# Local attention scores on 64 rows, with the transposed keys stored once

## The edit

The transposed keys of both key heads are kept once, 64 rows each, in columns 512 to 639 of `qks`; the values move to column 640 and a block has 832 columns in place of 960. One copy of 640 columns takes the place of three. A score matmul takes 64 rows of queries and keys, rows 0 to 63 for the first key head and 64 to 127 for the second; the mask matmuls keep their 128 rows.

```diff
--- before.py
+++ after.py
@@ -23,7 +23,7 @@
 NW = 42
 WS = 98
 NPAD = 15 + S + 35
-QKV = 960
+QKV = 832
 NX = 5
 NXR = 9
 WDC = [(0, 8), (8, 16), (16, 22)]
@@ -168,7 +168,7 @@
     qrot = [view(E0 + 13 + k, BF16, 512) for k in range(2)]
     krot = [view(E0 + 15 + 0.25 * k, BF16, P) for k in range(2)]
     tht = [view(E0 + 15.5 + 2 * k, F32, 512) for k in range(2)]
-    qks = [view(E0 + 19.5 + 1.875 * k, BF16, QKV) for k in range(2)]
+    qks = [view(E0 + 19.5 + 1.625 * k, BF16, QKV) for k in range(2)]
     bpad = view(E0 + 23.25, BF16, 1792)
     memT = view(195.625, BF16, KC, MEM)
 
@@ -465,9 +465,8 @@
             for h2 in range(2):
                 bk = mix.take(s_exp, 8 * n + 2 * pp + h2 + 1)
                 at["sc", n, pp, h2] = bk
-                q = qkv[:, n % 3, pp * P:(pp + 1) * P]
-                k0 = 512 + h2 * P
-                pe.matmul(bk[:, 0:w1].rearrange("p (a b) -> p a b", b=P), q, qkv[:, 0:len(kb), k0:k0 + P], start=True, stop=False)
+                r = slice(64 * h2, 64 * h2 + 64)
+                pe.matmul(bk[:, 0:w1].rearrange("p (a b) -> p a b", b=P), qkv[r, n % 3, pp * P:(pp + 1) * P], qkv[r, 0:len(kb), 512:640], start=True, stop=False)
                 side = [(s_, k) for s_, k in kb if k != 1]
                 for s_, k in side:
                     i = pe.matmul(bk[:, s_ * P:(s_ + 1) * P], ident[:], mask[:, k * P:(k + 1) * P], start=False, stop=(s_, k) == side[-1])
@@ -497,7 +496,7 @@
             pairs = [(s_, h2) for s_, _ in kb for h2 in range(2)]
             for x, (s_, h2) in enumerate(pairs):
                 pt = PTt[s_][:, 4 * h2:4 * h2 + 4, :] if n < NLP else PTd[:, 3 * h2 + s_:3 * h2 + s_ + 19:6, :]
-                i = pe.matmul(o, qkv[:, s_, 768 + 64 * h2:768 + 64 * h2 + P], pt,
+                i = pe.matmul(o, qkv[:, s_, 640 + 64 * h2:640 + 64 * h2 + P], pt,
                               start=(x == 0), stop=(x == len(pairs) - 1))
             i.then_inc(s_pv, 1)
 
@@ -774,9 +773,7 @@
             wact.wait_ge(d_qst[n % 2], 16 * (n // 2))
             pst = bank[5][:].bitcast(BF16)
             st = qks[n % 2]
-            act.copy(st[:, 0:512], pst[:, 0:512])
-            act.copy(st[0:64, 512:640], pst[0:64, 512:640])
-            act.copy(st[64:P, 640:768], pst[64:P, 512:640]).then_inc(a_qkc, 1)
+            act.copy(st[:, 0:640], pst[:, 0:640]).then_inc(a_qkc, 1)
 
         def a_tanh(n):
             wact.wait_ge(a_pj, 4 * n + (4 if n < NB - 1 else 2))
@@ -1034,7 +1031,7 @@
             turn(bank[2 + n % 2][:], 8, 0, False)
             wdve.wait_ge(a_pj, 4 * n + 2 + late)
             wdve.wait_ge(d_qst[n % 2], 16 * (n // 2))
-            vo = qks[n % 2][:, 768:960].rearrange("p (a d) -> p a d", a=3)[:, 0:3:2, :]
+            vo = qks[n % 2][:, 640:832].rearrange("p (a d) -> p a d", a=3)[:, 0:3:2, :]
             dve.tensor_copy(vo, bank[4][:, P:2 * P].rearrange("p (a d) -> p a d", a=2))
             turn(bank[4][:, 0:P], 2, 512, True)
             wdve.wait_ge(a_rp, n + 1)
```

## The program it belongs to

```python
qb = q.reshape(B, nb, BLOCK, N_KV_HEADS, G, HEAD_DIM)          # BLOCK 128, HEAD_DIM 64
# keys for query block i: blocks i-1, i, i+1 -> (B, nb, 3*BLOCK, Hkv, D)
kb = jnp.concatenate([kp[:, :-2], kp[:, 1:-1], kp[:, 2:]], axis=2)
...
s = jnp.einsum("bnqhgd,bnkhd->bnhgqk", qb, kb, preferred_element_type=jnp.float32) * scale
s = jnp.where(mask[None, :, None, None], s, -jnp.inf)
sk = sink.astype(jnp.float32).reshape(N_KV_HEADS, G)[None, None, :, :, None, None]
m = jnp.maximum(jnp.max(s, axis=-1, keepdims=True), sk)
p = jnp.exp(s - m)
denom = jnp.sum(p, axis=-1, keepdims=True) + jnp.exp(sk - m)
o = jnp.einsum("bnhgqk,bnkhd->bnqhgd", (p / denom).astype(v.dtype), vb)
```

## The kernel as it stood

| | |
|---|---|
| time, median of 3 runs | 1965.37 us (1958.94 to 1967.7) |
| the profiled execution: its time | 1959.99 us |
| its span on the slowest core | 1959.0 us |
| spans of the 8 cores | 1940.2 to 1959.0 us |
| TensorE busy in the span | 1798.1 us (92%), 9908 instructions |
| VectorE busy | 1089.6 us (56%) |
| ScalarE busy | 731.7 us (37%) |
| moved by DMA | 307.00 MB |

### One profiled run, no edit

One profiled execution on the slowest core, in us unless ns is written; L12 is line 12 of the kernel. 1 busy time (PEld: TensorE's weight loads), 2 busy tenths in 40 slices (PEclk: granted clock), 3 DMA queues, 4 the chain that ended last, 5 costly groups with the idle time before them and its releaser, 6 DMA issues.

```text
span 1959.0 us, 30683 instructions; the slowest of 8 cores (1940.2 to 1959.0 us)
## 1 busy us (share of the span) xinstructions
PE 1798.1 (92%) x9908; PEld 921.9 (47%) x10088; DVE 1089.6 (56%) x2413; ACT 731.7 (37%) x1597; POOL 112.2 (6%) x206
## 2 busy tenths in 40 slices
PE   8999997666676999999999999999999999999997
PEld 5555556543333444444444444444444444444443
DVE  6565665465544554664566476646645664653442
ACT  6454541144532343333334343433333343432210
POOL 1000100000000000000000000000000000000000
PEclk9999996588888999999999999999999999999999
DMA  8568643885018988843554474447435643644542
GB/s 190 123 166 210 182 129 127 281 216 160 6 27 125 204 198 235 235 142 108 171 184 129 109 235 140 124 135 230 143 110 155 200 129 107 210 129 124 193 145 102
DMA packets 188874, 307.00 MB, mean 157 GB/s; under 512 B 117846, under 2 KB 152200, under 8 KB 169383
## 3 DMA queue, kind: packets, MB, share of 16 engines
q1 hardware_dynamic: 183231, 272.14, 45.8%
q0 software_dynamic: 4768, 31.66, 9.8%
q10 hardware_dynamic: 720, 1.23, 0.2%
HBM read 254.25 MB, written 65.10 MB: 163 GB/s over the span
## 4 chain that ended last, share of the span: by engine, by line
PE 77%; DMA 7%; DVE 6%; issue 4%; ACT 3%; SPq 2%; POOL 1%; DVEq 0%; ACTq 0%; POOLq 0%
PE pair L684 13%; PE pair L657 13%; PE pair L668 12%; PE pair L407 10%; PE pair L546 5%; PE pair L563 5%; DMA arena<-arena 2%; PE pair L526 2%; PE pair L524 2%; PE pair L500 2%; PE pair L390 2%; PE pair L470 2%; DVE small L1064 2%; PE pair L532 2%; ACT arena L837 1%
## 5 line engine op out<-in xcount | busy, mean ns | idle before, releaser
L657 PE MATMUL pair<-arena 128*128 128x512 bf16 x1369 | 330.0, 380 | 3.8 <-DVE arena L1149 1.6
L668 PE MATMUL pair<-arena 128*128 128x512 bf16 x1378 | 329.3, 379 | 1.7
L684 PE MATMUL pair<-arena 128*128 128x512 bf16 x1371 | 317.8, 379 | 2.1 <-issue 0.2
L1108 DVE TENSOR_TENSOR arena<-pair,arena 128x512 f32<-128x512 f32 x192 | 129.3, 689 | 221.5 <-PE pair L526 78.3
L1064 DVE TENSOR_REDUCE small<-pair 128x1 f32<-128x384 f32 (+1 forms) x256 | 128.6, 544 | 204.4 <-PE pair L473 204.0
L795 ACT ACTIVATE arena<-pair,small 128x384 bf16<-128x384 f32 (+1 forms) x256 | 144.7, 570 | 228.1 <-DVE small L1068 227.2
L831 ACT ACTIVATE arena<-arena 128x1024 bf16<-128x1024 f32 x87 | 92.0, 1058 | 358.0 <-DVE arena L1108 335.8
L910 ACT ACTIVATE arena<-pair 128x512 f32<-128x512 f32 x176 | 104.7, 595 | 302.5 <-PE pair L657 243.9
L407 PE MATMUL pair<-arena 128*128 128x512 bf16 (+1 forms) x997 | 214.1, 356 | 2.6 <-DVE arena L1005 1.2
L657 PEld LDWEIGHTS pair<-arena 128*128 128x128 bf16 x1408 | 136.9, 98 | 162.0 <-issue 3.6
L668 PEld LDWEIGHTS pair<-arena 128*128 128x128 bf16 x1408 | 135.3, 98 | 151.9 <-issue 0.3
(11 more groups left out here) (116 smaller groups left out, 1985.3 us busy)
## 6 DMA issues: line engine op xcount, KB each, us to landing
arena<-s_gu SPq DMA_DIRECT2D x77, 1024.0 KB, 5.0
arena<-x SPq DMA_DIRECT2D x64, 512.0 KB, 7.6
arena<-s_wd SPq DMA_DIRECT2D x28, 1024.0 KB, 5.0
out<-arena SPq DMA_DIRECT2D x32, 512.0 KB, 8.3
arena<-w_gate_up POOLq DMA_DIRECT2D x11, 1024.0 KB, 11.0
s_gu<-arena SPq DMA_DIRECT2D x11, 1024.0 KB, 8.8
arena<-s_wd SPq DMA_DIRECT2D x14, 768.0 KB, 4.3
s_y<-arena SPq DMA_DIRECT2D x4, 2058.0 KB
```

The costliest lines, as they stand in the source:

```text
L657: i = pe.matmul(bank[2 * (c % 2)][:], w4[:, 0, k, (c % 2) * P:(c % 2 + 1) * P], hTf[:, k, :], start=(k == 0), stop=(k == KC - 1))
L668: i = pe.matmul(bank[2 * (c % 2) + 1][:], w4[:, 1, k, (c % 2) * P:(c % 2 + 1) * P], hTf[:, k, :], start=(k == 0), stop=(k == KC - 1))
L684: i = pe.matmul(bank[t][:], actT[:, c, t * P:(t + 1) * P], w3[:, c - c0, :], start=(c == 0), stop=(c == NFC - 1))
L1108: dve.tensor_tensor(xa, bk[:], xa, ALU.add).then_inc(done, 1)
```

## A guess before measuring

The prediction took TensorE to bound the kernel where the change acts. 416 changes of row extent at 0.085 us add 35 us, less 2 us for saved copies and transfers, giving about 1998 us, range 1958 to 2045.

## On the chip

The edit cost 1.6% of the run time.

After the change the kernel takes 1994.89 us (median of 4 runs, the fastest 1990.91) against 1962.46 us before, measured beside it; the ratio is 1.0164, with a 95% interval of 1.0128 to 1.02. It is slower, by about 32 us. The lines of these matmuls have numbers one lower in the profile of after: the score matmul is line 469, its mask matmul line 472, and the gate, up and down matmuls are 656, 667 and 683.

The account below looks back on a forecast made before the run.

Parts of the forecast that it names:

- main step: Score matmuls on 64 rows between matmuls on 128: the array empties at each change, 35 us in all; chance of emptying 0.65.
- That TensorE bounds the stretch where most of the scores lie: From 700 to 1850 us TensorE is busy for 1119.96 of 1150 us; copies and DMA saved bring at most 2 us.
- The size of a passage: Each change between 64 and 128 rows on TensorE was taken to cost 0.085 us, between 0 and 0.27.
- The upper bound: Per change of row extent: 0.17 us of record overlap plus 0.098 us of weight load, 0.27 us; 112 us in all.
- The count and the sum: 208 of 256 score matmuls in the saturated windows, with 416 changes: 416 x 0.085 = 35 us, less 2 us.
- The rival, no gap at all and about 1963 us,: The 64-row matmul follows without a gap, like neighbours of equal extent; about 1963 us; chance of ending within 0.5% 0.27.

## Review

### Why the prediction was right

The forecast was 1998 us, in a range of 1958 to 2045, and the kernel took 1994.89. Its main step was that TensorE, full where most of the scores lie, loses time whenever a matmul on 64 rows stands next to one on 128. The runs bear that step out. That the sum came so close is in part luck, as told below; and the range was wide enough to hold a change without any loss as well, so it is the runs that show the mechanism, and not the number.

**The main cause.** TensorE loses about 0.10 us each time it passes between a matmul on 64 rows and one on 128. A call of `scores` makes two score matmuls, each followed by its mask matmuls, and so four such passages: score on 64, masks on 128, score on 64, masks on 128. The time from a score's start to its mask's went from 0.162 to 0.265 us, and from a mask to the next score from 0.056 to 0.152; a whole call lost 0.42 us. With the 64 rows alone, on the old layout with the keys stored twice, the kernel was slower by a ratio of 1.0172 (95% interval 1.0116 to 1.0228), the whole loss; with the new layout and scores on 128 rows it stood at 0.9989 (0.9961 to 1.0018); with the changed kernel's two scores put side by side, which halves the passages and lets the two overlap, at 1.0009 (0.9984 to 1.0035).

**That TensorE bounds the stretch where most of the scores lie** was right. From 700 to 1850 us it was busy for 1119.96 of 1150 us at a granted clock of 1.00, so most of a gap in its stream lengthens the kernel. The one 640-column copy in place of three took ScalarE from 116.86 to 104.00 us in the projection, and the transfers shrank by 2.1 MB (307.00 to 304.90 MB). The prediction gave both together 2 us; with the new layout and 128-row scores no gain could be told from nothing.

**The size of a passage** was guessed at 0.085 us, between bounds of 0 and 0.27. It measured 0.096 us before a 64-row score and 0.103 after one. The upper bound had added the 0.17 us by which a score's record reaches past the start of the next matmul to 0.10 of weight load; what opened is less than half of the sum. The load does lose its head start: it begins with its own matmul, where before it began 0.22 us ahead. How the 0.10 us divide between that load and the emptying of the array was not told apart. (The Trainium skill, TensorEngine Tiling (Array Packing), Key Properties, states that changing the tiling mode drains TensorE. The traces agree that a change costs time, 0.10 us; they don't show that the draining is all of it.)

**The count and the sum** held because misses offset each other, and that is luck. The prediction counted 416 passages in the full windows from 700 to 1850 us, for 35 us. That stretch holds 192 of the 256 score matmuls, so 384 passages; 416 is the count from 564 us on, where the first gate matmul stands and the feed-forward windows begin (they don't begin at 700, as the description of the kernel has it; 700 is where TensorE becomes full). At the measured 0.42 us a call the 192 scores make 96 x 0.42 = 40 us. What the prediction left out is that TensorE still waited in this stretch, most of all for ScalarE. The first line is from the waits of TensorE before (slowest core, 690 to 1860 us), the second from those after (690 to 1890 us): in each stands who waits (TensorE, PE), for what (ScalarE, ACT), then us in total, times, longest.

```profile
PE pair L532 <- ACT arena L837: 12.3, 19, 1.1
```

```profile
PE pair L531 <- ACT arena L834: 4.6, 7, 0.7
```

From 705 to 1890 us all listed waits of TensorE sum to 21.7 us on the mean of the 8 cores before, and to 13.6 after. A TensorE that comes later finds more of its inputs ready, and so part of the loss is absorbed. Added up from start to start between the first and the last down matmul, the 94 score calls in it grew by 37.6 us on the mean core, waits before them included, and everything between them shrank by 9.5: together the 28 us by which the stretch grew. Another 5.2 us come ahead of it, where the other 68 scores lie, most of them while TensorE is not full; they were not taken apart.

**The rival, no gap at all and about 1963 us,** said that a 64-row matmul follows without a gap, as matmuls of equal rows do. That is so for two 64-row scores one behind the other, which even run together, and for 96 rows next to 128, where a score stays 0.16 us from its mask. It failed for 64 rows next to 128, the order that the change has.

### What to carry to other kernels

A matmul with half the rows was no cheaper here when it stood alone, and on a full TensorE it cost 0.2 us more, 0.1 on each side, when its neighbours used the whole array. Before cutting a contraction to 64 rows, look at what stands next to it in the stream: put matmuls of equal extent together, those of the two halves side by side, so that they overlap and pay for the passage. Padding with zeros to 128 rows, as the kernel did before, was as fast here (1963.0 us) as that better order (1965.0 us), and so a fair price where the order can't be had.

### What the runs showed of the hardware

- Two matmuls on rows 0 to 63 and 64 to 127, one behind the other, last 0.34 us together where one lasts 0.33, with both weight loads in 0.10 us. (The Trainium skill, TensorEngine Tiling (Array Packing), Key Properties, states that different tiles can load weights and multiply in parallel; the trace agrees.)
- Next to matmuls on 128 rows, 96 rows behave as 128: 0.16 us from the score to the next start. 64 rows: 0.27 us.
- Where the stream passes between 64 and 128 rows, the weight load does not start early: 0.22 us of head start became none. With 96 rows next to 128 the 0.22 us stayed.
